# Weights of a transformer layer converted on their first use, memory tokens projected between units, and retention in ten steps per unit

## The diff under test

- The 24 conversions are gone. In the first slot GpSimd loads each dense weight block from the float32 input straight into its `WS` buffer, converting on the way; SP then stores the block to the bfloat16 copy in DRAM, and slots 1 to 3 load from it as before. A buffer is loaded again only when this store is done as well.
- In the first stage the own columns have two buffers (`XOP`) and are loaded one unit earlier.
- The memory keys and values are projected behind units 3 to 6 in four portions, with `w_v` loaded into the buffers of `w_k`.
- Retention is ten steps per unit. Queries are projected a unit ahead. VectorE copies the output from PSUM to a float32 tile `ROF`, and squares, root, norm and transposition are steps of their own that fall into later steps than the output's.

The core of the diff:

```diff
-    MW = {(0, 0): pa([128, 8, 512], BF16), (0, 1): pa([128, 8, 512], BF16), (1, 0): WIN[5], (1, 1): WIN[6]}
+    MW = [pa([128, 8, 512], BF16) for _ in range(2)]
+    XOP = [XO, pa([128, 8, 256], BF16)]
+    ROF = pa([128, 512], F32)
...
-        for u in range(9):
-            if u == 1:
-                yield 6, ("m2",)
-            for j in range(13):
-                if u < 8 and j < 8:
-                    yield 4, ("p2", u, j)
-                if u > 0:
-                    yield (4, 2, 4, 2, 4, 3, 4, 5, 3, 3, 2, 3, 2)[j], ("r2", u - 1, j)
-        yield 12, ("mret",)
+        def unit_work(v):
+            t0, t1 = 2 * v, 2 * v + 1
+            steps = [[(0.22, ("qT", t0)), (0.1, ("sq", t0 - 1))],
+                     [(0.45, ("kT", t0)), (0.1, ("rr", t0 - 1))],
+                     [(0.1, ("no", t0 - 1))],
+                     [(0.45, ("sc", t0)), (0.22, ("U", t0, 0)), (0.22, ("roT", t0 - 1))],
+                     [(0.22, ("U", t0, 1))],
+                     [(0.65, ("ro", t0)), (0.45, ("kT", t1))],
+                     [(0.1, ("sq", t0)), (0.22, ("qT", t1))],
+                     [(0.1, ("rr", t0)), (0.45, ("sc", t1)), (0.22, ("U", t1, 0))],
+                     [(0.1, ("no", t0)), (0.22, ("U", t1, 1))],
+                     [(0.22, ("roT", t0)), (0.65, ("ro", t1)), (0.45, ("hl", v))]]
+            for j in range(10):
+                if v < 7:
+                    yield 1.73, ("p2", v + 1, j) if j < 8 else ("pq", 2 * (v + 1) + j - 8)
+                for c, tok in steps[j]:
+                    if tok[1] >= 0:
+                        yield c, tok
...
     for u in range(8):
         PLAN += [("p1", u)] + ([("m1",)] if u == 0 else [])
-    PLAN += [("memp",)]
+        PLAN += {3: [("mk", 0)], 4: [("mk", 1)], 5: [("mv", 0)], 6: [("mv", 1)]}.get(u, [])
+    PLAN += [("rt",)]
...
     def w_free(i):
-        return full(*w_last.get(i - 3, ("none",))) if i >= 3 else after("fence", "b")
+        waits = [full(*w_last.get(i - 3, ("none",)))] if i >= 3 else [after("fence", "b")]
+        if 3 <= i < W_SLOT0 + 3 and WL[i - 3][5]:
+            waits.append(after("wb%d" % ((i - 3) % 3), i - 3))
+        return waits
...
# VectorE
+        def ret_outputs(t):
+            dve.wait_ge(*full("ro", t))
+            if t:
+                dve.wait_ge(*after("rob", t - 1))
+            dve.tensor_copy(out=ROF, in_=PS[:, bank("ro", t), :]).then_inc(*read_mark("ro", t))
+            if t < 15:
+                dve.tensor_copy(out=S16, in_=S).then_inc(*mark("s16", t + 1))
...
# GpSimd
-        def convert(lo, hi):
-            for n, (key, (src, dst)) in enumerate(WB.items()):
-                if lo <= n < hi:
-                    pool.dma_start(out=dst, in_=src).then_inc(*dma_mark("cv%d" % (n // 4), n))
...
         def project_first(u):
-            load_xo(u + 1)
+            if u < 7:
+                load_xo(u + 2)
             load_x8(u + 2)
...
-            if u >= 1:
-                convert(2 * (u - 1), 2 * u)
-            if u == 7:
-                for cbk in range(2):
-                    pool.wait_ge(*full(*(("sk", 7, 3), ("sv", 7, 3))[cbk]))
-                    pool.dma_start(out=MW[1, cbk][:, :, :], in_=WD["w_v"][cbk].rearrange("p (k n) -> p k n", k=8)).then_inc(*dma_mark("mw1%d" % cbk))
+        def mem_keys(cbk):
+            pool.wait_ge(*full("mk", 4 * cbk + 3))
+            pool.dma_start(out=MW[cbk][:, :, :], in_=WD["w_v"][cbk].rearrange("p (k n) -> p k n", k=8)).then_inc(*dma_mark("mw%d" % cbk, 1))
...
-                if u < 5:
-                    convert(14 + 2 * u, 16 + 2 * u)
...
+        def load_weight(i):
+            key, name, pair, nk, ncols, cv = WL[i]
+            for w in w_free(i):
+                pool.wait_ge(*w)
+            flat = WS[i % 3].rearrange("p k n -> p (k n)")
...
+                pool.dma_start(out=flat[:, 0:nk * ncols], in_=pair[0]).then_inc(*dma_mark("w%d" % (i % 3), i))
...
         def dense(s, kind, *a):
+            if s == 0:
+                for i in W_LOADS.get((kind,) + a, ()):
+                    load_weight(i)
...
# SyncE, per weight block of a slot
                 if s == 0:
-                    group = list(WB).index(cv) // 4
-                    sp.wait_ge(*after("cv%d" % group, 4 * group + 3))
-                sp.wait_ge(*w_free(i))
-                sp.dma_start(out=WS[i % 3].rearrange("p k n -> p (k n)")[:, 0:nk * ncols], in_=src).then_inc(*dma_mark("w%d" % (i % 3), i))
+                    sp.wait_ge(*w_ready(*key))
+                    sp.dma_start(out=pair[1], in_=slot).then_inc(*dma_mark("wb%d" % (i % 3), i))
+                    W_COPY[cv] = i
+                else:
+                    sp.wait_ge(*after("wb%d" % (W_COPY[cv] % 3), W_COPY[cv]))
+                    for w in w_free(i):
+                        sp.wait_ge(*w)
+                    sp.dma_start(out=slot, in_=pair[1]).then_inc(*dma_mark("ws%d" % (i % 3), i))
```

More of the change, by code:

```diff
@@ L162, in build_program @@
     SMALL = T("SMALL", [128, 5 * 40 + 8], F32)
-    ARENA_BYTES = 143360
+    ARENA_BYTES = 143744
     ARENA = T("ARENA", [128, ARENA_BYTES // 2], BF16)
@@ L296, in build_program @@
     w_last = {}
+    W_SLOT0 = len([1 for w in WL if w[0][0] == 0])
     def wslot(*key):
@@ L305, in w_ready @@
         i = WI[key]
-        return after("%s%d" % ("w" if WL[i][5] else "wc", i % 3), i)
+        return after("%s%d" % (("w" if key[0] == 0 else "ws") if WL[i][5] else "wc", i % 3), i)
     def tiles_of(s):
@@ L412, in retention_work @@
     def retention_work():
-        for u in range(9):
-            if u == 1:
-                yield 6, ("m2",)
-            for j in range(13):
-                if u < 8 and j < 8:
-                    yield 4, ("p2", u, j)
-                if u > 0:
-                    yield (4, 2, 4, 2, 4, 3, 4, 5, 3, 3, 2, 3, 2)[j], ("r2", u - 1, j)
-        yield 12, ("mret",)
+        def unit_work(v):
[16 more added lines that the diff above has]
+                        yield c, tok
+        for j in range(8):
+            yield 1.73, ("p2", 0, j)
+        yield 6, ("m2",)
+        for t in range(2):
+            yield 1.73, ("pq", t)
+        for v in range(8):
+            yield from unit_work(v)
+        for tok in (("sq", 15), ("rr", 15), ("no", 15), ("roT", 15)):
+            yield 1, tok
+        yield 6, ("mret",)
     def retention_tokens():
@@ L492, in project_first @@
                 ins.then_inc(*full_mark("sk", u, i))
-            pe.wait_ge(*after("xo", u))
+            pe.wait_ge(*after("xp%d" % (u % 2), u))
+            xo_t = XOP[u % 2]
             if u == 0:
@@ L522, in mixed_first, with mem_values @@
                 tokens_by("a", WIN[cb], lambda kc: XMT[:, kc, :], (nm,), NM)
-        def memp():
-            pe.wait_ge(*after("memt"))
-            for cbk in range(2):
[L527 to L538, removed]
+        def mem_keys(cbk):
+            if cbk == 0:
+                pe.wait_ge(*after("memt"))
+            pe.wait_ge(*after("mw%d" % cbk, 0))
+            for fc in range(4):
+                job = ("mk", cbk * 4 + fc)
+                b = claim("a", *job)
+                for kc in range(8):
+                    ins = pe.matmul(PS[:, b, 0:256], MW[cbk][:, kc, fc * 128:(fc + 1) * 128], MEMT[:, kc, :], start=kc == 0, stop=kc == 7)
+                ins.then_inc(*full_mark(*job))
+        def mem_values(cbk):
+            pe.wait_ge(*after("mw%d" % cbk, 1))
+            for mc in range(2):
+                tokens_by("a", MW[cbk], lambda kc: MEMT[:, kc, mc * 128:(mc + 1) * 128], ("mv", cbk, mc))
+            if cbk == 1:
+                alias("pe_end", "memp")
         def project_second(u, j):
@@ L551, in project_second, with project_query @@
                 alias("pe_end", "p2", u)
+        def project_query(t):
+            if t % 2 == 0:
+                pe.wait_ge(*after("xo", 8 + t // 2))
+            c0 = (t % 2) * 128
+            tokens_by("d", WIN[0], lambda kc: XO[:, kc, c0:c0 + 128], ("q", t))
         def mixed_second():
@@ L561, in mixed_second @@
             transposes(b, QB[0], 4, NM).then_inc(*full_mark("mqT"))
[L563 to L573, removed]
-                for i in range(2):
[L575 to L665, removed]
-                alias("pe_end", "ret", u)
@@ new lines, in k_trans @@
+        def k_trans(t):
+            u, a = t // 2, (t % 2) * 2
+            for i in range(2):
+                pe.wait_ge(*after("kbf", u, a + i))
+                pe.wait_ge(*done("rv", u, a + i))
+            b = claim("d", "kT", t)
+            for i in range(2):
+                for h in range(4):
+                    n = i * 4 + h
+                    ins = pe.transpose(PSB[:, b, n * 128:(n + 1) * 128], KBF[u % 2][:, a + i, h * 128:(h + 1) * 128], IDENT)
+            ins.then_inc(*full_mark("kT", t))
@@ new lines, in q_trans, with ret_scores @@
+        def q_trans(t):
+            pe.wait_ge(*after("qbf", t))
+            b = claim("d", "qT", t)
+            transposes(b, QB[t % 2], 4).then_inc(*full_mark("qT", t))
+        def ret_scores(t):
```

(150 more changed lines are left out.)

243 lines of the change are left out of this document (87 added, 156 removed).

## What the kernel has to compute

```python
D_MODEL, SEQ, BATCH, N_MEM, D_FF = 1024, 4096, 4, 256, 2816
def trunk_layer(x, mem_k, mem_v, ...):
    rq, rk, rv, rg, sq, sk, sv = split(x @ w_in)         # each 512 wide
    rq, rk = rope(rq, pos), rope(rk, pos) * 128 ** -0.5
    ro, ret_state = retention(rq, rk, rv, ret_s0, chunk)  # 4 heads, recurrent state
    ro = ro * rsqrt(mean(square(ro), -1) + RMS_EPS)
    ro = ro * silu(rg)
    so = stick_breaking_attention(sq, k_all, v_all, pos)  # 8 heads
    x = layer_norm(DN_ALPHA * x + concat([ro, so]) @ w_o)
    x = layer_norm(DN_ALPHA * x + memory_attention(x, mem_k, mem_v, w_q_mem, w_o_mem))
    f, conv_state = conv_ffn(x, conv_past, w_up, conv_w, conv_b, w_down)
    return layer_norm(DN_ALPHA * x + f), sk, sv, ret_state, conv_state
# for the new streams: mk = mem_prompt @ w_k_mem, mv = mem_prompt @ w_v_mem
```

## Where the time went without the edit

| | before |
|---|---|
| time of the slowest core, median of 3 | 2554.36 us (2548.5 to 2644.58) |
| profiled execution, own time | 2548.5 us |
| profiled execution, span | 2548.7 us |
| span of the 8 cores | 2535.0 to 2548.7 us |
| granted TensorE clock, share of full speed | 0.857 to 0.869 |
| busy PE / DVE / ACT / POOL | 74% / 51% / 56% / 9% |
| DMA moved | 230.78 MB |
| HBM read / written | 272.55 / 51.25 MB |

### One profiled run, no edit

The page is one execution under the profiler, slowest core; times in us unless marked ns, Lnnn a source line. Parts: engine busy times, 40 slices in busy tenths (PEclk is TensorE's granted clock), DMA queues, the critical chain, the costliest instruction groups (busy, mean ns, idle before and its releaser), DMA issues.

```text
span 2548.7 us, 39068 instructions; the slowest of 8 cores (2535.0 to 2548.7 us)
## 1 busy us (share of the span) xinstructions
PE 1891.8 (74%) x10676; PEld 859.0 (34%) x10676; DVE 1297.6 (51%) x2821; ACT 1427.3 (56%) x2296; POOL 230.3 (9%) x246
## 2 busy tenths in 40 slices
PE   4764444665888777878788777898878888866795
PEld 2431122333443332433333333333323333323342
DVE  0100014535455554467766755556474564565686
ACT  1200112322565665767877577889668798943462
POOL 1000000100000000001111100111010021110131
PEclk9977677777898876898999888999889999987897
DMA  9799976753242104411121421221141112142232
GB/s 165 128 160 143 156 136 127 115 97 76 50 79 49 27 15 152 110 52 52 67 69 47 143 101 29 73 70 67 59 160 48 55 65 79 65 145 83 83 133 92
DMA packets 59757, 230.78 MB, mean 91 GB/s; under 512 B 7248, under 2 KB 25248, under 8 KB 45216
## 3 DMA queue, kind: packets, MB, share of 16 engines
q0 software_dynamic: 19952, 104.19, 22.9%
q1 hardware_dynamic: 35248, 122.01, 14.0%
q10 hardware_dynamic: 4352, 2.10, 0.3%
HBM read 272.55 MB, written 51.25 MB: 127 GB/s over the span
## 4 chain that ended last, share of the span: by engine, by line
PE 43%; ACT 14%; DVE 13%; DMA 13%; issue 12%; another core or an unknown queue 3%; ACTq 1%; DVEq 1%; POOL 0%; SPq 0%; POOLq 0%
PE PS L864 9%; PE PS L479 6%; PE PS L962 5%; ACT ARENA L1147 4%; PE PS L856 4%; PE PS L823 3%; DMA ARENA<-ckt 3%; PE PS L807 3%; ACT ARENA L1143 3%; PE PS L827 2%; DMA ARENA<-xot 2%; PE PS L842 2%; DMA sgr<-ARENA 2%; DMA mk_o<-ARENA 2%
## 5 line engine op out<-in xcount | busy, mean ns | idle before, releaser
L864 PE MATMUL PS<-ARENA 128*128 128x512 bf16 (+1 forms) x2080 | 444.3, 367 | 48.0 <-DVE ARENA L1726 32.0
L1143 ACT ACTIVATE ARENA<-PS 128x1024 f32<-128x1024 f32 (+4 forms) x333 | 299.8, 900 | 201.1 <-PE PS L810 92.6
L1241 ACT ACTIVATE ARENA<-PS 128x1024 bf16<-128x1024 f32 (+3 forms) x320 | 287.5, 898 | 72.2 <-PE PS L827 65.4
L479 PE MATMUL PS<-ARENA 128*128 128x512 bf16 (+1 forms) x1096 | 275.2, 407 | 57.1 <-DMA ARENA<-w_v 32.7
L1147 ACT ACTIVATE ARENA<-ARENA 128x1024 bf16<-128x1024 f32 (+4 forms) x333 | 310.6, 933 | 1.3
L864 PEld LDWEIGHTS PS<-ARENA 128*128 128x128 bf16 x2080 | 190.1, 102 | 274.6 <-issue 107.1
L1626 DVE TENSOR_TENSOR ARENA<-ARENA 128x1024 bf16<-128x1024 bf16 (+3 forms) x288 | 174.3, 605 | 121.2 <-ACT ARENA L1147 86.7
L1900 POOL TENSOR_TENSOR ARENA<-ARENA 128x512 f32<-128x512 f32 (+1 forms) x88 | 147.4, 1675 | 717.3 <-DVE ARENA L1751 717.3
L807 PE MATMUL PS<-ARENA,KT 64*128 64x512 bf16 (+3 forms) x640 | 161.3, 371 | 58.6 <-ACT ARENA L1241 58.0
L962 PE MATMUL PS<-ARENA 128*128 128x512 bf16 (+1 forms) x748 | 182.2, 395 | 29.7 <-DVE ARENA L1762 29.6
L1302 ACT ACTIVATE ARENA<-PS,CONVP 128x512 f32<-128x512 f32 (+1 forms) x220 | 151.4, 699 | 87.3 <-PE PS L864 71.2
(11 more groups left out here) (189 smaller groups left out, 2254.3 us busy)
## 6 DMA issues: line engine op xcount, KB each, us to landing
ARENA<-w_up SPq DMA_DIRECT2D x40, 1024.0 KB, 5.0
ARENA<-xu POOLq DMA_DIRECT2D x16, 1024.0 KB, 13.3
ARENA<-w_dn SPq DMA_DIRECT2D x16, 1024.0 KB, 4.9
ARENA<-lnp POOLq DMA_DIRECT2D x24, 512.0 KB, 5.2
w_up<-w_up POOLq DMA_DIRECT2D x10, 1024.0 KB, 34.7
ARENA<-xot POOLq DMA_DIRECT2D x16, 512.0 KB, 8.7
ARENA<-w_o SPq DMA_DIRECT2D x8, 1024.0 KB, 5.8
ARENA<-w_q SPq DMA_DIRECT2D x8, 1024.0 KB, 5.8
```

Source lines behind the costliest of these rows:

```text
L479: ins = pe.matmul(PS[0:rows, b, :], xt(kc), wt[:, kc, :], start=kc == 0, stop=kc == 7)
L864: ins = pe.matmul(PS[:, b, 0:n], wslot(*wkey)[:, kc, fc * 128:(fc + 1) * 128], XT[:, kc, c0:c0 + n], start=kc == 0, stop=kc == 7)
L1143: act.activation(out=EXPZ_of(z, rows), in_=z, func=AF.Exp, scale=0.125).then_inc(*mark("expz", *key))
L1241: act.activation(out=ATT[it["x"]][:, :, it["q0"]:512], in_=z_of(it), func=AF.Exp, scale=0.125).then_inc(*read_mark("z", *it["job"]))
```

## Timing with the edit

New time over old: 0.9409, so faster.

The changed kernel is faster: ratio 0.9409 to the kernel before, 95% interval 0.9373 to 0.9446. It took 2395.12 and 2403.23 us in two executions, against 2548.5 us for the profiled one of before. The plain median of all four executions is 2459.8 us (before: 2599.47), because in the other executions measured here, two of either kernel, one die ran at a lower granted clock; these are left out of the ratio and of all that follows, except that the profiled execution of the retention part alone was such a one, and of it only the undisturbed cores 4 to 7 are used.

What follows compares the result with a forecast made beforehand. DMA was taken to bound the first stage, 90% busy; 105 us gained there plus 55 us in the retention stage, less 30 us in the first slot, gave 130 us off 2550, so 2420 us, range 2340 to 2480.

Steps and rivals of the forecast that it cites:

- Conversions at 7.1 us each, 99 us in all: First stage: fourteen conversions writing 14.7 MB, priced at 148 GB/s, cost 99 us; without them it ends about 95 us sooner.
- The own columns earlier and the memory tokens between units: First stage: loading own columns a unit earlier and placing memory tokens between units keeps DMA work dense, perhaps 10 us gained.
- The norm in later steps: Retention stage: PE waits 58.7 us in 16 stops for the norm on DVE; moving it later gains 45 us.
- The last ten conversions: Retention stage: without the last ten conversions, cache loads are no longer slowed, 10 us gained.
- The first slot, 30 us lost: First slot: 15 us lost at its start, where three blocks queue ahead of everything, plus exposed blocks; 30 us in all.
- The ten exposed blocks: First slot: some ten weight blocks whose converting loads are not hidden, about 1.5 us lost for each.
- The named way to a slower kernel: First slot: converting loads take 34.7 us each, ten exposed blocks cost 30 us each, near 2690 us; slower: chance 0.03.

## Review

### Why the prediction was right, and where it was not

The direction, the range and nearly the size were right: 2420 us were predicted with a range of 2340 to 2480, and the changed kernel took 2395 to 2403 us. The sum was 105 us gained in the first stage and 55 in the retention stage, and 30 lost in the first slot, so 130 us of gain; the stages gave 124.6 + 60.9 - 28.3, with 1.7 us lost in the rest, 155.5 us on the median of the cores and 147 us on the slowest. Part of this closeness is luck, as errors of single terms cancel.

**The main cause** is that 14 conversions of weight blocks from DRAM to DRAM no longer run in the first stage, which DMA binds. With the weight part of the change alone the kernel had a ratio of 0.9424, the whole change 0.9409; the first stage went from 401.8 to 265.8 us, and with the weight part undone in the changed kernel it was back at 399.8. TensorE felt the conversions through late transfers. On one core it had stood still 73.3 us for banks that ScalarE freed late, as ScalarE waited 150.8 us for its stores; 34.1 us for its own columns; and 32.7 us for a weight. Without the conversions 12.7 us of these 140.1 were left. The work was mostly not removed but moved: HBM writes are the same 51.25 MB, and reads fell by 23.6 of 272.55 MB. In the first slot the DMA engines were 26% busy, so the same converting costs 28 us there, in place of 136 us in the first and 35 us in the retention stage.

**Conversions at 7.1 us each, 99 us in all, by the mean rate of the stage.** The mechanism was right, the term too small: with the weight part alone 136 us were gained. The stage's DMA busy time says it: 362 us before, 229 us after, 9.5 us for each conversion. The prediction priced each by its written bytes at the mean 148 GB/s, but without them the same engines moved 173 GB/s at the same share. So with the conversions the engines were busy longer per written byte than without them. Whether the conversions themselves took that time, or slowed the loads and stores beside them, was not measured. The lesson is about the estimate: a mean rate of a mixture undersizes the part that pulls the rate down.

**The own columns earlier and the memory tokens between units, 10 us gained.** This step failed. The second buffer gave nothing (first stage 265.6 us with it and 265.8 without, in kernels whose memory tokens come last and whose conversions are gone), and the memory tokens between units cost about 10 us (277.2 against 265.6 us, and 275.4 against 265.6 within one session). With the conversions kept, both steps together left the stage at 401.6 us, as before, 401.8: some 140 us of TensorE's waits were gone and 146 us of others had come. The prediction saw the move as filling gaps in DMA. It did not follow the outputs: two small buffers, whose store took 26 us to land while DMA was full, stopped VectorE for 25.5 us and through it TensorE for 15.4 us. At the end of the stage those stores land in 2.6 us in the median, as the kernel with the memory tokens put back shows. The failed 10 us and the conversions' missing 37 us, 136 measured for 99 counted, partly cancel: 105 us were predicted for the stage, 124.6 measured.

**The norm in later steps, 45 us.** Too large: the retention part alone shortened its stage by 25.5 us, from 563.5 to 538.0. In the changed kernel TensorE's wait for the norm is 18.3 us instead of 58.7, so 40 us went, but 21.8 us of waits for the masked scores came, which VectorE also does. So the waits were probably in part for VectorE itself, whichever of its steps came next; how much would go with less work there was not tried.

**The last ten conversions, 10 us by freer cache loads.** Too small: the weight part alone took 35.4 us off the retention stage. TensorE had waited 42.4 us for cached keys; in the changed kernel it waits 4.3 us. The two errors in this stage cancel, and that 55 us predicted met 60.9 us measured is luck.

**The first slot, 30 us lost.** Right in size, 28.3 us, with another split. At its start 15 us were counted, since three weight blocks queue ahead of everything; TensorE waits 20.9 us there for the retention outputs behind them. With these outputs loaded first the slot was as long, and VectorE's wait for the residual rows, 22.7 us, held TensorE 16.1 us. The ten exposed blocks, counted as 15 us, were not there: 0.6 us for the up blocks, and 10.1 us for a single block of `w_om`. A converting load of an up block landed in 10.5 us in the median. The named way to a slower kernel, near 2690 us, needed the 34.7 us that a conversion had taken.

### What to carry to other kernels

Before moving or merging transfers, look at the DMA share by stage: 14 conversions cost 136 us in a stage where DMA was 89% busy, and the converting loads and stores of all 24 blocks cost 28 us in one where it was 26% busy. In such a full stage, its bytes at the mean rate can price a transfer too low: here they gave 99 us for 136. When a small job is put in the middle of a stage bound by DMA, follow its outputs as well: a buffer that waits for a store can stop an in-order engine, and what stands behind it.

### What the runs showed of the hardware

Stores issued by SyncE were held back by conversions that GpSimd issued. The 512 KB store of keys landed in 43.8 us (median of eight) in the kernel before and in 18.9 us with the weight part alone; in the changed kernel it took 22.7 us with the conversions put back and 10.0 us without. The conversions are not all of it: with them kept, and own columns and memory tokens moved, the store took 23.0 us. What in that move did it was not looked into. The Trainium skill, "DMA: Bandwidth & Descriptors", section "Issuing engines are not separate DMA queues", says that DMAs of all issuing engines run on the same 16 DMA engines and interleave there. The trace agrees, with 43.8 against 18.9 us.

Moving one load ahead of three 1024 KB loads in the queue brought its landing from 35.0 to 8.3 us, and the slot nothing that can be told from noise (516.8 against 516.9 us within one session): TensorE then waited through VectorE for loads further behind, with 22.7 us for the residual rows.

TensorE's granted clock was higher where it was fed more steadily; the traces show the two together. Its two levels are 1.2 and 2.4 GHz, and a stretch's figure is the mean as a share of 2.4. For the same 1114 products of the first stage it was 0.80 before, where TensorE stood still for 182 of 402 us, and 0.93 with the weight part alone, where it stood still for 62 of 270 us (core 7, first before, then with the weight part alone); its busy time fell from 220 to 208 us with that.

```profile
0.00:402.00 402.00, 219.80 (x1114) 111.37 (x1114) 51.66 (x100) 53.52 (x96) 25.00 (x51) 0.80 0.90 148
0.00:270.00 270.00, 208.48 (x1114) 107.48 (x1114) 51.95 (x100) 53.82 (x96) 17.81 (x37) 0.93 0.88 166
```
